# A decoder step with a state-space mixer and 32 experts: state blocks scanned in pairs, another order of TensorE around the router, and a root on a dummy word near the end

### What does this kernel compute?

```python
def s5_ssm(u, h0, a_re, a_im, log_dt, b_re, b_im, c_re, c_im, d_skip):
    ...
    bu = jnp.einsum('gnc,bsgc->bsgn', b_bar, uf.astype(jnp.complex64))
    bu = bu.at[:, 0].add(a_bar * h0)
    a_seq = jnp.broadcast_to(a_bar, bu.shape)
    def combine(left, right):
        a1, b1 = left
        a2, b2 = right
        return a1 * a2, a2 * b1 + b2
    _, states = lax.associative_scan(combine, (a_seq, bu), axis=1)
    c = lax.complex(c_re.astype(f32), c_im.astype(f32))
    y = jnp.einsum('gcn,bsgn->bsgc', c, states).real + d_skip.astype(f32) * uf
    return y, states[:, -1]
...
def moe(h, w_router, b_router, w1, b1, w2, b2):
    logits = jnp.dot(h.astype(jnp.float32), w_router.astype(jnp.float32)) + b_router.astype(jnp.float32)
    top_v, top_i = lax.top_k(logits, TOP_K)
    gates = jax.nn.softmax(top_v, axis=-1)
    ...
    def expert_block(args):
        xb, e = args
        a = jnp.dot(xb, w1[e]) + b1[e]
        x_glu = jnp.minimum(a[:, :D_FF], SWIGLU_LIMIT)
        x_lin = jnp.clip(a[:, D_FF:], -SWIGLU_LIMIT, SWIGLU_LIMIT)
        mid = x_glu * jax.nn.sigmoid(SWIGLU_ALPHA * x_glu) * (x_lin + 1.0)
        return jnp.dot(mid, w2[e]) + b2[e]
    ...
...
# one step: z = rmsnorm(x) @ w_in -> q, k, v, u;  attention(q, k, v, caches) and s5_ssm(u)
# x = x + concat(rmsnorm(attn), rmsnorm(glu(gelu(y)))) @ w_out
# x = x + moe(rmsnorm(x)); output rmsnorm(x), new k and v rows, last states
```

### What does the change do?

State blocks are worked in pairs. The four scans of a block over 128 tokens become two scans of a pair over 512 values each; both parts of both blocks stand behind one another, and a decay that is zero at each part's first value parts them. The decay is a written-out tile of 512 values, which ScalarE makes (`decays`) between its evictions; it waits for VectorE's second scan of the pair two before, since there are two such tiles. The state carried to the second half is added to its first value by two small operations. GpSimd's operations are as wide. TensorE's order in this stage is by pairs. Around the router TensorE adds the residual in other places, the bias of the second expert matrix stands around the product that broadcasts the experts' order and counts, one sum has 32 output rows in place of 128, and VectorE copies two tables to all quadrants earlier. A root of a dummy word stands ahead of the last squares. (Tiles, waits and names that follow from this are left out.)

```diff
+                g = parts(ssm_hi[:, b, :])
+                tt(ssm_p[:, 0], g, angles(pair, 0), ALU.mult)
+                link(tt(ssm_p[:, 1], g, angles(pair, 1), ALU.mult))
+                tt(ssm_h[:, b, :, 0, HALF:], ssm_p[:, 0, :, 0, :], ssm_p[:, 1, :, 1, :], ALU.subtract)
+                tt(ssm_h[:, b, :, 1, HALF:], ssm_p[:, 0, :, 1, :], ssm_p[:, 1, :, 0, :], ALU.add).then_inc(S["hhi"], 1)
...
+            def decays(pair):
+
+                if pair < 2:
+                    act.wait_ge(S["exps"], 1)
+                    act.wait_ge(S["prmT"], 1)
+                else:
+                    act.wait_ge(S["g1"], pair - 1)
+                d = parts(decay[pair % 2])
+                A(d[:, :, :, 0], bc(ones[:, 0:2].unsqueeze(1), [P, 2, 2]), ACT.Copy, scale=0.0)
+                for k in range(2):
+                    ins = A(d[:, k, :, 1:], bc(ones[:, 1:].unsqueeze(1), [P, 2, HALF - 1]), ACT.Copy, scale=prm[:, PA_R, 2 * pair + k:2 * pair + k + 1])
+                ins.then_inc(S["dec"], 1)
+
             for n, c in enumerate([12, 13, 14, 15] + list(range(12))):
                 if n == 3:
                     act.wait_ge(S["bT_ps"], 1)
                     A(bT[:, :, :], ps[:, 0:2, :], ACT.Copy).then_inc(S["bT"], 1)
                 act.wait_ge(S["proj"], n + 1)
                 A(qkvu[:, c, :], ps[:, 4 + n % 2, 0:NTOK], ACT.Copy).then_inc(S["proj_ev"], 1)
+                if n in (3, 4):
+                    decays(n - 3)
+                if n >= 6 and n % 2 == 0:
+                    decays(n // 2 - 1)
                 if n == 4:
                     act.wait_ge(S["bus_ps"], 1)
                     A(bus.rearrange("p (k n c) -> p n k c", k=4, n=4), ps[:, 0:4, 0:256].rearrange("p n (k c) -> p n k c", k=4), ACT.Copy).then_inc(S["bus"], 1)
 
+            decays(7)
...
+            A(st[:, 93:94], st[:, 94:95], ACT.Sqrt)
...
-                tt(ssm_a[:, :, :], buf, bc(er.unsqueeze(1), [P, 4, HALF]), ALU.mult)
-                tt(ssm_b[:, 0:2, :], buf[:, 2:4, :], bc(ei.unsqueeze(1), [P, 2, HALF]), ALU.mult)
-                tt(ssm_b[:, 2:4, :], buf[:, 0:2, :], bc(ei.unsqueeze(1), [P, 2, HALF]), ALU.mult).then_inc(S["bu_used"], 1)
-                dve.wait_ge(S["bu_used"], i + 1)
-                tt(ssm_a[:, 0:2, :], ssm_a[:, 0:2, :], ssm_b[:, 0:2, :], ALU.add)
-                link(tt(ssm_a[:, 2:4, :], ssm_a[:, 2:4, :], ssm_b[:, 2:4, :], ALU.subtract))
-                decay = bc(prm[:, PA_R, i:i + 1], [P, HALF])
-                if i >= 2:
-                    dve.wait_ge(S["hhi"], i - 1)
-                    dve.wait_ge(S["yps"], i - 1)
-                dve.tensor_tensor_scan(ssm_g[:, b, 0, 0, :], decay, ssm_a[:, 0, :], 0.0, ALU.mult, ALU.add)
-                link(dve.tensor_tensor_scan(ssm_g[:, b, 1, 0, :], decay, ssm_a[:, 2, :], 0.0, ALU.mult, ALU.add))
-                gr, gi = ssm_g[:, b, 0, 0, :], ssm_g[:, b, 1, 0, :]
-                tt(ssm_b[:, 0, :], gr, er, ALU.mult)
-                tt(ssm_b[:, 1, :], gi, er, ALU.mult)
-                tt(ssm_b[:, 2, :], gi, ei, ALU.mult)
-                link(tt(ssm_b[:, 3, :], gr, ei, ALU.mult))
-                tt(ssm_h[:, b, 0, 0:HALF], ssm_b[:, 0, :], ssm_b[:, 2, :], ALU.subtract)
-                tt(ssm_h[:, b, 1, 0:HALF], ssm_b[:, 1, :], ssm_b[:, 3, :], ALU.add).then_inc(S["hlo"], 1)
-                dve.wait_ge(S["hlo"], i + 1)
-                dve.tensor_tensor_scan(ssm_g[:, b, 0, 1, :], decay, ssm_a[:, 1, :], ssm_h[:, b, 0, HALF - 1:HALF], ALU.mult, ALU.add)
-                dve.tensor_tensor_scan(ssm_g[:, b, 1, 1, :], decay, ssm_a[:, 3, :], ssm_h[:, b, 1, HALF - 1:HALF], ALU.mult, ALU.add).then_inc(S["g1"], 1)
...
+                driven = ps[:, 6:8, :].rearrange("p i (r a t) -> p i r a t", r=2, a=2)
+                er, ei = angles(pair, 0), angles(pair, 1)
+                dve.wait_ge(S["bu"], pair + 1)
+                if pair >= 1:
+                    dve.wait_ge(S["g1"], pair)
+                for r in range(2):
+                    tt(part(by_half, r), driven[:, :, r], er, ALU.mult)
+                for r in range(2):
+                    ins = tt(part(turned, r), driven[:, :, 1 - r], ei, ALU.mult)
+                ins.then_inc(S["bu_used"], 1)
+                dve.wait_ge(S["bu_used"], pair + 1)
+                tt(by_half[:, :, :, 0, :], by_half[:, :, :, 0, :], turned[:, :, :, 0, :], ALU.add)
+                link(tt(by_half[:, :, :, 1, :], by_half[:, :, :, 1, :], turned[:, :, :, 1, :], ALU.subtract))
+                if pair >= 2:
+                    dve.wait_ge(S["hhi"], pair - 1)
+                    dve.wait_ge(S["yps"], pair - 1)
+                dve.wait_ge(S["dec"], pair + 1)
+                link(dve.tensor_tensor_scan(ssm_lo, decay[b], ssm_a[:, 0:512], 0.0, ALU.mult, ALU.add))
+                tt(back[:, 0], parts(ssm_lo), er, ALU.mult)
+                link(tt(back[:, 1], parts(ssm_lo), ei, ALU.mult))
+                tt(ssm_h[:, b, :, 0, 0:HALF], back[:, 0, :, 0, :], back[:, 1, :, 1, :], ALU.subtract)
+                tt(ssm_h[:, b, :, 1, 0:HALF], back[:, 0, :, 1, :], back[:, 1, :, 0, :], ALU.add).then_inc(S["hlo"], 1)
+                dve.wait_ge(S["hlo"], pair + 1)
+                for k in range(2):
+                    first = by_half[:, 1, k, :, 0]
+                    ins = stt(first, ssm_h[:, b, k, :, HALF - 1], prm[:, PA_R, 2 * pair + k:2 * pair + k + 1], first, ALU.mult, ALU.add)
+                link(ins)
+                dve.tensor_tensor_scan(ssm_hi[:, b, :], decay[b], ssm_a[:, 512:1024], 0.0, ALU.mult, ALU.add).then_inc(S["g1"], 1)
...
+            def in_all_quadrants(table):
+                for q in range(1, 4):
+                    ins = dve.tensor_copy(table[32 * q:32 * q + 32, :, 2], table[0:NS, :, 2])
+                return ins
+
+            link(ins)
+            in_all_quadrants(gate)
...
-            for table in (gate, posm):
-                for q in range(1, 4):
-                    ins = dve.tensor_copy(table[32 * q:32 * q + 32, :, 2], table[0:NS, :, 2])
-            link(ins)
...
             bu(0)
-            bu(1)
             bu_samples()
             project(4)
             project(5)
-            for i in range(1, NI):
-                if i + 1 < NI:
-                    bu(i + 1)
-                if i <= 10:
-                    project(5 + i)
-                elif i == 11:
+            for pair in range(1, NPAIR):
+                if pair <= 5:
+                    project(4 + 2 * pair)
+                elif pair == 6:
                     for n in range(6):
                         kv_tokens(n)
                 else:
-                    keys(i - 12)
-                c_h(i - 1)
-                if i >= 12:
-                    scores(i - 12)
-            c_h(NI - 1)
+                    keys(1)
+                bu(pair)
+                if pair <= 5:
+                    project(5 + 2 * pair)
+                elif pair == 6:
+                    keys(0)
+                else:
+                    scores(1)
+                    keys(2)
+                c_h(pair - 1)
+                if pair == 6:
+                    scores(0)
+            scores(2)
+            keys(3)
+            scores(3)
+            c_h(NPAIR - 1)
...
+            def residual(q):
+
+                mm(ps[:, q, :].rearrange("p (t n) -> p t n", t=2), ident, x[:, 0:2, NQ * q:NQ * q + NQ], start=True, stop=True, skip_group_check=True)
+
+            pe.wait_ge(S["xT_a"], 4 + 4)
+            residual(0)
             pe.wait_ge(S["xT_a"], 4 + 5)
             pe.wait_ge(S["xT_d"], 4 + 1)
             for k in range(2):
@@ -1494,18 +1552,16 @@
                     j = 4 * k + q
                     ins = mm(ps[32 * q:32 * q + 32, 5, 0:NTOK], wr[:, j, :], accT[:, j, :], start=(k == 0), stop=(k == 1), skip_group_check=True)
             ins.then_inc(S["lgT"], 1)
+            residual(1)
             pe.wait_ge(S["lgs"], 1)
             for t, (t0, n) in enumerate(TILES):
                 ins = mm(ps[0:n, 6, 32 * t:32 * t + 32], lgT[:, t0:t0 + n], stack, start=True, stop=True)
             ins.then_inc(S["lg"], 1)
...
+            residual(2)
+            residual(3)
+            for q in range(4):
                 mm(ps[32 * q:32 * q + 32, 4, 0:NQ], ident[0:NS, 0:NS], x[0:NS, 2, NQ * q:NQ * q + NQ], start=True, stop=True, skip_group_check=True)
...
-                ins = mm(ps[:, 7, 96:128], ones[0:m, :], rt_s[0:m, u, 1, :], start=(u == 0), stop=(u == 2))
+                ins = mm(ps[0:NEXP, 7, 96:128], ones[0:m, 0:NEXP], rt_s[0:m, u, 1, :], start=(u == 0), stop=(u == 2))
             for u in range(3):
                 m = TILES[u][1]
                 ins = mm(ps[0:NEXP, 7, 128:129], rt_s[0:m, u, 1, :], ones[0:m, 0:1], start=(u == 0), stop=(u == 2))
             ins.then_inc(S["posps"], 1)
-            residual(2)
-            residual(3)
             pe.wait_ge(S["gates"], 1)
             for t, (t0, n) in enumerate(TILES):
```

(100 more changed lines are left out.)

21 lines of the change are left out of this document (3 added, 18 removed).

### What does the profiler show before the change?

How to read it: one execution, slowest core, us unless ns; L and a number is a source line. 1 busy time by engine, 2 the same in 40 slices (tenths; PEclk the granted TensorE clock), 3 DMA queues, 4 the chain that set the end, 5 groups by cost and what they waited for, 6 DMA issues and landing times.

```text
span 1281.8 us, 30002 instructions
## 1 busy us (share of the span) xinstructions
PE 1109.1 (87%) x10851; PEld 504.3 (39%) x10852; DVE 427.3 (33%) x1361; ACT 212.4 (17%) x377; POOL 81.2 (6%) x189
## 2 busy tenths in 40 slices
PE   5999788999997889988798986799899967999885
PEld 4766445444442334433243432233334322444332
DVE  4999854532221212222222211122222211222221
ACT  3102433121111111111111110011111111111112
POOL 2268400000000000000000000000000000000000
PEclk9999998968998989999899988899999988999997
DMA  8424692951499999999999999999999999999995
GB/s 246 155 83 142 193 352 88 396 238 54 206 419 420 421 420 370 420 421 420 382 419 421 421 420 419 421 368 420 421 419 380 420 420 420 386 418 422 419 420 227
DMA packets 81108, 446.25 MB, mean 348 GB/s; under 512 B 16768, under 2 KB 18112, under 8 KB 32256
## 3 DMA queue, kind: packets, MB, share of 16 engines
q1 hardware_dynamic: 81024, 445.00, 86.2%
HBM read 442.46 MB, written 2.51 MB: 347 GB/s over the span
## 4 chain that ended last, share of the span: by engine, by line
PE 51%; DMA 20%; SPq 14%; DVE 8%; issue 5%; ACT 1%; POOL 1%; DVEq 0%; ACTq 0%
PE ps L1582 19%; SPq L469 11%; PE ps L1590 9%; DMA low<-in_w_moe_dram 7%; DMA ring<-in_w_moe_dram 7%; DMA w_glu<-in_w_moe_dram 5%; PE ps L1562 4%; PE ps L1575 3%; PE ps L1552 3%; PE ps L1457 2%; DMA ring<-in_w_in_dram 2%; PE ps L1570 1%; PE ps L1216 1%; PE ps L1550 1%; PE ps L1607 1%
## 5 line engine op out<-in xcount | busy, mean ns | idle before, releaser
L1582 PE MATMUL ps<-ring,uni 128*32 128x512 f32 x2032 | 249.5, 629 | 75.8 <-issue 55.0
L1582 PEld LDWEIGHTS ps<-ring,uni 128*32 128x32 f32 x2032 | 64.0, 114 | 254.0 <-issue 211.2
L1123 DVE TENSOR_SCALAR uni<-ps 128x256 f32<-128x256 f32 x51 | 21.7, 425 | 334.8 <-PE ps L1582 334.8
L1590 PE MATMUL ps<-ring,uni 128*32 128x256 f32 x1792 | 105.6, 381 | 5.3 <-DMA ring<-in_w_moe_dram 5.2
L1145 DVE COPY uni<-ps 128x256 f32<-128x256 f32 x51 | 21.6, 424 | 218.3 <-PE ps L1570 218.3
L753 ACT ACTIVATE uni<-uni 128x256 f32<-128x256 f32 x51 | 21.2, 416 | 438.3 <-DVE uni L1123 438.3
L1562 PE MATMUL ps<-uni 128*32 128x256 f32 x1248 | 80.1, 391 | 0.0
L753 ACT ACT_TABLE_LOAD x51 | 65.4, 1283 | 85.8 <-issue 85.8
L1590 PEld LDWEIGHTS ps<-ring,uni 128*32 128x32 f32 x1792 | 54.6, 110 | 45.7 <-DMA ring<-in_w_moe_dram 8.5
L1216 PE MATMUL ps<-accT,ring 128*128 128x288 f32 x256 | 67.1, 419 | 0.2 <-DMA ring<-in_w_in_dram 0.2
L1552 PE MATMUL ps<-uni 32*128 32x256 f32 x832 | 61.3, 410 | 0.0
(11 more groups left out here) (378 smaller groups left out, 1302.4 us busy)
## 6 DMA issues: line engine op xcount, KB each, us to landing
ring<-in_w_moe_dram SPq DMA_DIRECT2D x232, 1024.0 KB, 24.4
tmp<-in_w_moe_dram SPq DMA_DIRECT2D x38, 1024.0 KB, 25.5
kv_rows<-in_w_moe_dram SPq DMA_DIRECT2D x19, 1024.0 KB, 22.6
w_glu<-in_w_moe_dram SPq DMA_DIRECT2D x19, 1024.0 KB, 26.4
mixer<-in_w_moe_dram SPq DMA_DIRECT2D x19, 1024.0 KB, 25.1
uni<-in_w_moe_dram SPq DMA_DIRECT2D x19, 1024.0 KB, 26.2
accT<-in_w_moe_dram SPq DMA_DIRECT2D x19, 1024.0 KB, 26.6
low<-in_w_moe_dram SPq DMA_DIRECT2D x19, 1024.0 KB, 26.9
```

The lines of the kernel that those rows point to most:

```text
L1582: ins = mm(hidden(q), xe[:, k % 2, quarter(k // 2)], slot(turn, k)[:, :, NQ * q:NQ * q + NQ], start=False, stop=(k == 7), skip_group_check ...
L1590: ins = mm(ps[quarter(q), 7, 0:NQ], mt[:, m, quarter(k - 8)], slot(turn, k)[:, m, NQ * q:NQ * q + NQ], start=(k == 8 and m == 0), stop=(k ...
```

### What were the times without the change?

| what | value |
|---|---|
| time, median of 3 (lowest, highest) | 1283.28 us (1282.97, 1283.71) |
| profiled execution: its time, its span | 1283.62 us, 1281.8 us |
| busy, share of the span: PE, DVE, ACT, POOL | 87%, 33%, 17%, 6% |
| DMA between 352 and 1250 us | mostly 416 to 422 GB/s, a few slices of 32 us at 364 to 392 |
| PE busy in 53:106.7 / 106.7:133 / 133:152 us | 53.7 of 53.7 / 24.4 of 26.3 / 13.8 of 19.0 |
| DVE busy in 53:106.7 / 106.7:133 / 133:152 us | 50.1 of 53.7 / 25.3 of 26.3 / 14.9 of 19.0 |
| granted clock of PE: 240:262, 262:270, 270:297, 297:303 us | 1.00, 0.74, 0.50, 0.76 |
| ScalarE's eviction of one block of k or v rows (L643) | about 0.6 us |

### Faster or slower?

| | before | after |
|---|---|---|
| median of 4 runs (lowest, highest) | 1283.12 us (1282.13, 1283.71) | 1268.70 us (1268.03, 1269.05) |
| profiled execution: time, span | 1283.62, 1281.8 us | 1268.76, 1267.0 us |
| instructions of DVE, of POOL | 1361, 189 | 1233, 117 |
| DVE busy, POOL busy | 427.3, 81.2 us | 407.2, 72.7 us |

What follows compares the result with a forecast made beforehand. TensorE was taken to bound state-stage pairs 1 to 5 and the work around the router. State stage +4.8, router -1.6 and end -1.0 summed to +2.2 us, so 1285.5 us; range 1278 to 1289 us.

Steps and rivals of the forecast that it cites:

- Around the router TensorE is the bound ... -1.6 us.: Around the router: residuals fill TensorE's idle 0.94 and 0.57 us, and the narrower sum saves some tenths; -1.6 us.
- strongest way to a faster kernel: Router to experts: gaps filled, TensorE keeps the full clock, VectorE's routing bounds, about 8 us go; 1277.5 us.
- TensorE needs 12.3 us as well: State stage, two blocks: two projections at 4.15 us, two C products at 1.05 and two drives at 1.12.
- +4.8 us: State stage: its end at 157 us against 152.4 before, after waits for drives and the last decay tile.
- the bound of pairs 1 to 5: State stage: VectorE's pair estimated at 10 to 11 us, so TensorE bounds these pairs, which save almost nothing.
- The wait for the last decay tile: After the projections: tile waits for pair 5's second scan, about 119.5; ScalarE's evictions queue behind, TensorE waits until about 121.5.
- The experts' weight stream ... carries the shift to the end.: Experts: their weight stream starts when the router is done, so the earlier stages' shift reaches the kernel's end.
- The root, -1.0 us.: Kernel's end: the table load of 1.28 us ahead of the root leaves the path; -1.0 us.
- The other theory of the fall: Around the router: clock fell later because the state stage moved work 3.4 us earlier; old order then gives 1270 to 1271 us.

Runs made afterwards that it cites:

- first residual late: Changed kernel with only the first residual product moved from ahead of the router's first product to behind it; 1270.72 us, ratio to the kernel before 0.9899.
- first residual early: Kernel before with the first residual product, without its small part, moved ahead of the router's first product; 1280.04 us, ratio to the kernel before 0.9976.

### Why was the prediction wrong?

The prediction was 1285.5 us, in a range of 1278 to 1289; the measured time is 1268.7. The cause of the gain, outright: TensorE's granted clock between the router and the experts. The kernel before let TensorE idle for 0.94 us right after its short transposes, the clock fell from 2.4 to 1.2 GHz there and stayed low for 34 us; the changed kernel fills that time with a residual product, the clock holds 10 us longer, counted from the transposes, and is low for 17 us only. The stretch from the transposes to the first expert went from 38.4 to 26.3 us. This larger part of the gain belongs to the order around the router: with that order alone put back, the stretch was 38.45 us again and the kernel took 1278.0 us. The rest is the state stage (3.5 us) and the end (1.0 us), less 1.5 us that the first expert lost. The clock's part shows in the kernel before with nothing but two filler products added to its idle times: 6.3 us less in the stretch, the time a ratio of 0.9961 (0.9946 to 0.9976) of before.

How much of the 12.1 us is the clock can be estimated from the traces by counting each microsecond at the low clock for half, as if all work there ran at half speed. The stretch before is then 21.4 us (34.1 low), after it is 19.3 (14.0 low), and with the old order put back 21.4 again. So some 10 us are the clock and 2 us the rest, mostly the four small residual products put together: with that alone done to the kernel before, the same count gives 19.8 us.

- **"Around the router TensorE is the bound ... -1.6 us."** This step failed, and it is the one that decides the outcome; -12.1 us were measured. It counted the idle times as lost microseconds and left each product's duration at what it was at the low clock (2.15 us for the router's first product, 1.18 in the changed kernel); what the clock would give back stood at nothing in the sum. The prediction did have it as its strongest way to a faster kernel: with filled gaps the full clock stays up to the experts, "about 8 us go", 1277.5 us. That was given too little chance and too small a size, and its mechanism held only in part, as the clock still fell at 272.9 us, 14 us ahead of the first expert. The profile before had the moment: a granted clock of 0.74 over 262 to 270 us, after 1.00, puts the fall at about 265.8 us, inside the idle time of 0.94 us that ended at 266.30.
- **The two steps share the miss.** Measured less forecast is -17.0 us between the two profiles: -10.5 around the router and -8.3 in the state stage, against +1.8 elsewhere, mostly the first expert. With the router forecast right alone the sum would still have been near 1275 us.
- **Products side by side were missed in both stages.** Around the router four residual products of 32 rows by 32 columns took about 1.0 us each when they stood apart at the low clock, 0.54 at the full one, and take 0.63 us together when they follow each other. In the kernel before, with those four put together and nothing else changed, the stretch was 7.6 us shorter; by the same count as above about 1.6 of it is their own time and 6 the clock, which was low for 22 us of the stretch in place of 34. The Trainium skill, "TensorE: Matmul & The Clock Gate", section "Part 3: Packing small matmuls — row/col tiling", says that small matmuls on different row or column groups of the array run concurrently; the traces agree, eight matmuls in 1.13 us where four took 1.12.
- **"TensorE needs 12.3 us as well" for a pair, "+4.8 us" for the stage.** Wrong in size and sign. A pair bound by TensorE took 10.2 us, since the drives of two blocks (4 matmuls each) last as long as those of one, and so do the C products. The sum doubled both. VectorE's last pair took 9.4 us (133.3 to 142.7), where 10.5 was counted, and a pair 13.5 before. The stage ended at 148.8 us in place of 157 forecast and 152.4 before. Over all profiles its end is at 145.5 to 148.8 us in the four kernels with pairs, and 151.2 to 152.4 in the four without: 4.6 us between the means.
- **GpSimd was left out of the pairs in the middle.** The forecast had TensorE as the bound of pairs 1 to 5. From 80 to 106.7 us GpSimd was busy for 25.8 of 26.7 us, with masked copies of the queries (4.6 us) and the sample steps beside its part of the pairs, and TensorE stood idle for 4.64 us ahead of a C product. In this wait and in the next one the clock fell and was low for 6.8 us each (95.4 to 102.3, 115.9 to 122.7), where the kernel before had one such time of 3.4 us between 60 and 145 us. No run took GpSimd's work away, so what these waits cost is not priced.
- **The wait for the last decay tile.** Right in mechanism: TensorE, with the first of the transposes of keys and values done, stood idle for 6.17 us behind ScalarE's last decay tile, and went on with them at 118.5 us. The wait was forecast to last until about 121.5. The stage gained although it paid for this wait; what the kernel would take without it was not run.
- **"The experts' weight stream ... carries the shift to the end."** Right: from the end of the first expert's first 64 matmuls to the last sums it takes 959.9 us before and 960.1 after. These 64 matmuls lost 1.5 us, as the clock was still low up to 290.0 us: 8.55 us, where they took 7.07 at the full clock before.
- **The root, -1.0 us.** Right: the end takes 7.5 us in place of 8.5. Squares and roots share a table here: ahead of the squares there was one load (of 1.28 us) for Square and then a second for Sqrt; with the dummy root in front one load serves both. The Trainium skill, "ScalarE: Activation LUTs", section "Table sets: the hidden batching unit", advises to batch calls by set and not by function; the trace agrees, two loads of 1.28 us became one.
- **The other theory of the fall**, that the moment is set by where the work stands in time, does not hold: with the state stage 6 us earlier and the old order, the clock fell at the same idle time, at 260 us in place of 266.

### What carries over to other kernels?

Read TensorE's granted clock beside each idle time of the engine: where it falls from 1.00 to 0.50 at a short wait, the price is not the wait but every product until the clock is back, and work that has to be done anyway, put into the wait, can buy many times its length (0.94 us filled gave 4 us of the stretch alone, and 12 with the rest of the order). Put small products that use different rows or columns of the array directly behind one another, before you add up their durations: here four took 0.63 us together, and 0.54 us each where they stood apart at the same clock. Look at every engine's load once a stage is made shorter: here GpSimd became the one that TensorE waited for. A duration from a row counts only together with the clock at which it was read.

### What did the runs show of the hardware?

- An idle time of 0.94 us after some 5 us of 128x128 and 32x32 transposes went with a fall to 1.2 GHz in each of the four profiles that had it (before, router part put back, first residual late, small products together); the fall came inside that idle time, 1.7 to 2.0 us after the last 128x128 transpose that alternates with small ones. In the four without it the clock fell 8.8 to 12.3 us after that point.
- The length of an idle time alone did not decide: in the changed kernel one of 1.05 us, ended at 269.26, was followed by 3.7 us at the full clock, and in the kernel with the two fillers the clock fell 3.7 us after the last idle time, one of 0.33 us.
- How long the low clock lasts varies widely: 34 us with the old order, 27 us with the first residual early in it, 17 us in the changed kernel, 6.8 us the first time in the two kernels that had the idle time and the small products together. Both of these came back before the small products ran, during four large matmuls without a small one between, or 0.4 us after them. With the first residual early in the kernel before, the idle time of 0.58 us, 4 us after the transposes at the full clock, was followed by 4.7 more us at 1.00.
- The order of four products on two different row groups does not matter, only that they are adjacent: 1.13 and 1.14 us for eight matmuls in both orders.
- Adding products can make a kernel faster: two fillers, 1278.2 us against 1283.1 us.
